# W_conv_out of the gated short convolution: float32 matmuls from the landed weights, or three fp32r products of split parts

## The chip, the cores and the metric

One Trainium2 chip, eight cores. Each core computes 128 of the 1024 rows of the sequence, and the 128 rows before them where the block needs their keys, values and convolution inputs; the cores exchange nothing. The time is that of the slowest core in microseconds of the device, for one execution of the whole block.

## The reference

One decoder block in float32. With `h = RMSNorm(x)` of the middle part:

```python
p = h @ w_in[l]
c0 = 3 * CONV_WIDTH
gb, gc, vc = jnp.split(p[..., :c0], 3, axis=-1)
...
y_conv = (gb * causal_depthwise_conv(gc * vc, conv_w[l])) @ w_conv_out[l]
...
y_attn = sliding_window_attention(q, k, v, sinks[l]) @ w_attn_out[l]
g = jax.nn.sigmoid(h @ w_branch_gate[l] + b_branch_gate[l]).reshape(B, S, N_BRANCHES, D_MODEL)
merged = g[:, :, 0] * y_conv + g[:, :, 1] * y_attn
x = x + merged @ w_out[l]
```

Before and after this part stands a SwiGLU layer (width 1024 to 2816 and back) on the normed `x`, added with weight 1/2.

## The kernel before, in words

**Stages.** All weights come as one stream of pieces of 128 x 1024 float32, and two pieces make a slab, one DMA of 1 MB. The stream is consumed in a fixed order: the first SwiGLU, q, k and v, then 40 pieces of the plan (`CONVP` on: for each of eight channel tiles m the pieces C, v, gate, B, gate), 8 pieces of W_conv_out (`YC`), 8 of W_attn_out (`YA`), 8 of W_out (`OUTP`), and the second SwiGLU. In what follows YC0 to YC7 and YA0 to YA7 are the pieces of two of these stages, and gate 15 is the last piece ahead of YC0.

**Two ways to multiply.** A split piece is rounded by ScalarE to an fp32r copy (`w_hi`, `split_hi`), VectorE subtracts that from the landed piece (`w_lo`, `split_lo`), and TensorE forms three fp32r products of each tile: hi x w_hi, lo x w_hi, hi x w_lo (`products`). A whole piece is not touched by either: TensorE reads the landed buffer with float32 matmuls (`whole_products`), each of which is two instructions in the trace. Whole are the C, v and B pieces and, in the kernel before, the YC pieces.

**Order.** Nothing is scheduled at run time. Each engine has a loop over pieces p, written by hand. At step p ScalarE does `split_hi(p + 4)` and VectorE does `split_lo(p + 3)`, ahead of the other work hooked to p, and each waits in this order for what it needs. The split parts stand in a ring of five (`RING`), so `split_hi` of the n-th split piece waits until the (n-5)-th was multiplied. Work hooked to pieces: attention in four groups g (scores, exps, inverse of the sums, a normalization on GpSimd, `turn_probs`, `weigh`), the convolution (`conv_u`, `tap0`, `conv_taps`), the branch gates (`gate`, `sigmoid`), and later `conv_branch`, `merge`, `turn_merged`.

For group 3, `turn_probs` stands on TensorE just ahead of YC0 and `weigh` just ahead of YC4. On VectorE `inverse(3)` is followed by `conv_u(7)`, `o_lo_part(2)`, `conv_taps(7)`, `gate(3)`, `probs_lo_part(3)` and `o_lo_part(3)`. `turn_merged(0)` stands on TensorE ahead of YA6 and waits for `merge(0)`, which VectorE does after the w_lo of YA7:

```python
if p in (YA - 2, YA):
    conv_branch((p - YA + 2) // 2)
if p == YA + PPC:
    merge(0)
```

**Buffers.** Landed slabs have eight places (`raw`) and from slab 70 on two more (`more`). The queue of SyncE issues a slab when both pieces that were in its place are free: a whole piece when it is multiplied, a split one when its w_lo is made (`raw_free`). The queue works in order, and slab 69 takes the place of YC6 and YC7.

Of the kernel before, what the change touches and what calls it, by code (L numbers as in the profile page):

```python
# [20 lines left out]
P = 128  # L21
# [60 lines left out]
def whole(p):  # L82

    if CONVP <= p < YC:
        return PLAN[p - CONVP][0] != "gate"
    return YC <= p < YA


SPLIT = [p for p in range(PIECES) if not whole(p)]
# [34 lines left out]
def block_program(nc, x_rows, x_t, tiles0, pieces0, slabs, table, vectors, biases, out):  # L124
    with ExitStack() as ctx:
# [3 lines left out]
        def sem(name):  # L129
            return ctx.enter_context(nc.semaphore(name))  # L130
# [8 lines left out]

        with nc.sbuf_tensor("y32", [P, D], F32) as y32:
            pass
        g_hi = sb("g_hi", [P, PART], F32R)
        g_lo = sb("g_lo", [P, PART], F32R)
        O0, M0 = D, 2 * D
        with nc.sbuf_tensor("xt", [P, KT, 2 * P], F32) as xt:
            pass
        with nc.sbuf_tensor("more", [P, MORE, 2 * PIECE], F32) as more:
# [61 lines left out]
            "k_normed", "k_turned", "k_hi_ready", "k_ready"))  # L211
        diag_made, rs_spread, rs2_ready = sem("diag_made"), sem("rs_spread"), sem("rs2_ready")
        h32_ready = sem("h32_ready")
        u_made, tap0_done, y_ready = sem("u_made"), sem("tap0_done"), sem("y_ready")
        scored, shifted, exps_done, probs_turned, probs_hi, probs_ready = (sem(s) for s in (
            "scored", "shifted", "exps_done", "probs_turned", "probs_hi", "probs_ready"))
        inverted, normalized, weighed, o_hi, o_ready = (sem(s) for s in (
# [38 lines left out]
        def raw_piece(p):  # L256
            return raw_slab(p // 2)[:, p % 2 * PIECE:(p % 2 + 1) * PIECE]
# [60 lines left out]
        def _(pe):  # L318
# [25 lines left out]
            def whole_products(p, terms):  # L344
                pe.wait_ge(*landed(p))
                for dst, stationary, moving, first, stop in terms:
                    last = pe.matmul(dst, stationary, moving, start=first, stop=stop)  # L347
                last.then_inc(multiplied, 1)
# [161 lines left out]
            def channels(p, kind, m):  # L510

                b = {"C": 2, "v": 3, "B": 6}[kind]
                if m == 0:
                    pe.wait_ge(*((v_ready, 1) if kind == "B" else (q_squared, 2)))
                elif kind == "B":
                    pe.wait_ge(y_ready, m)
                else:
                    pe.wait_ge(u_made, m)
                raw_w = raw_piece(p)
                whole_products(p, [(bank[:, b, 0:CONV], raw_w[:, k * P:(k + 1) * P], h32[:, k, :],  # L520
                                    k == 0, k == KT - 1) for k in range(KT)])
# [13 lines left out]
                    channels(p, kind, i)  # L535


            for i in range(2 * PPC):
                between(YC + i)
                kk, c, j = i // PPC, i // 2 % 2, i % 2  # L540
                if i == 0:

                    pe.wait_ge(u_made, KT)
                if i == 2:

                    pe.wait_ge(y_ready, KT)
                k0 = 4 * kk + 2 * j
                if c == 0:
                    pe.wait_ge(y_ready, k0 + 2)
                raw_w = raw_piece(YC + i)  # L550
                whole_products(YC + i, [(bank[:, (3, 6)[c], :], y32[:, k * P:(k + 1) * P],
                                         raw_w[:, (k - k0) * N:(k - k0 + 1) * N], k == 0, k == KT - 1)
                                        for k in (k0, k0 + 1)])

            def turn_merged(c):
                pe.wait_ge(merged, c + 1)
# [54 lines left out]
        def _(act):  # L611
# [179 lines left out]
            def tap0(m):  # L791
                act.wait_ge(u_made, m + 1)
                if m >= 2:
                    act.wait_ge(y_ready, m - 1)
                nc.scalar.activation(cv[:, m % 2, 2, 0:P], cv[:, m % 2, 0, 0:P], ACT.Copy,
                                     scale=vec[:, T_TAP + 3 * m:T_TAP + 3 * m + 1]).then_inc(tap0_done, 1)

            def exps(g):
                kv, t0, buf = group(g)
                act.wait_ge(shifted, g + 1)  # L800
                if g:
                    act.wait_ge(probs_turned, g)
                for i in range(4):
                    r = 2 * (t0 + i) + kv
                    nc.scalar.activation(prob[:, i, :],
                                         bank[:, i // 2, i % 2 * 256:(i % 2 + 1) * 256], ACT.Exp,
                                         bias=shift[:, buf, i:i + 1], scale=qk_rs[:, r:r + 1],
                                         accum_out=den[:, buf, i:i + 1])
                nc.scalar.activation(esink[:, buf, :], esink[:, buf, :], ACT.Exp).then_inc(exps_done, 1)
# [33 lines left out]
            for p in range(CONVP, OUTP):  # L843
                if p == CONVP:
                    kv_read()
                split_hi(p + AHEAD)
                if p == CONVP:
                    q_hi_part(1)
                if p == CONVP + 2:
                    square_root(2, 20)  # L850
                if p == TURN_KEYS_AT:
                    k_hi_part()
                if p - 1 in CONV_AT:
                    tap0(CONV_AT[p - 1])
                attention(p)
                if p - 1 in GATE_AT and GATE_AT[p - 1] == 1:

                    act.wait_ge(gate_read, 2)
                    load_bias(1, 6)
                if p in SIGMOID_AT:  # L860
                    sigmoid(SIGMOID_AT[p])
                if p == YA + PPC + 2:
                    merged_hi(0)
# [32 lines left out]
        def _(dve):  # L896
# [195 lines left out]
            def conv_taps(m):  # L1092
                u, y = cv[:, m % 2, 0, :], cv[:, m % 2, 2, 0:P]
                dve.wait_ge(tap0_done, m + 1)
                for k in (1, 2):
                    settle(nc.vector.scalar_tensor_tensor(
                        out=y, in0=u[:, k:k + P], scalar=vec[:, T_TAP + 3 * m + k:T_TAP + 3 * m + k + 1], in1=y,
                        op0=ALU.mult, op1=ALU.add))
                dve.wait_ge(multiplied, AT["B", m] + 1)
                nc.vector.tensor_tensor(y32[:, m * P:(m + 1) * P], bank[:, 6, HALO:CONV], y, ALU.mult)\  # L1100
                  .then_inc(y_ready, 1)

            def maximum(g):
# [77 lines left out]
            for p in range(CONVP, OUTP):  # L1181
                if p == CONVP + 1:
                    kv_sums()
                weights(p)
                if p == CONVP:
                    v_lo_part()
                    q_lo_part(1)
                if p == CONVP + 3:
                    norm_keys()
                if p == TURN_KEYS_AT + 1:  # L1190
                    k_lo_part()
                if p - 1 in CONV_AT:
                    conv_u(CONV_AT[p - 1])
                if p - 1 in TAPS_AT:
                    conv_taps(TAPS_AT[p - 1])
                if p in GATE_AT:
                    gate(GATE_AT[p])
                attention(p)
# [4 lines that stand above are left out]
                if p == YA + PPC + 2:  # L1203
                    merged_lo(0)
# [120 lines left out]
```

## Time and profile before

| what | value |
|---|---|
| median of 3 runs (438.4 to 438.85) | 438.49 us |
| the profiled execution, its own time | 438.75 us |
| span of its slowest core (core 1) | 437.0 us |
| spans of the eight cores | 435.2 to 437.0 us |
| TensorE busy in the span | 419.6 us (96%) |
| VectorE, ScalarE, GpSimd busy | 294.8, 260.1, 9.4 us |

The execution's own time is 1.75 us longer than its slowest core's span: what lies around the first and the last instruction. All rows below are of that core, in microseconds from its first instruction. A matmul's printed duration runs to the modelled end of its results, so the rate of matmuls is read from their starts.

### The profile page before, as it was taken

How to read it: one execution, taken by the hardware profiler on the slowest of the kernel's cores; microseconds unless marked ns; L12 is line 12 of the kernel's file. 1: busy time of each engine (PE TensorE's matmuls, PEld its weight loads, DVE VectorE, ACT ScalarE, POOL GpSimd, SP SyncE). 2: the span in 40 equal slices, each digit the busy share in tenths (PEclk: the TensorE clock that was granted, in tenths of full speed). 3: DMA queues.
4: the chain of work that ended last, by engine and by line, in shares of the span. 5: the costliest groups of instructions: out<-in, count | busy, mean ns of one | idle time of the engine just before them, and what ended most of it. 6: DMA issues, size and time to landing. Idle time of an engine off the chain costs nothing.

```text
span 437.0 us, 5748 instructions; the slowest of 8 cores (435.2 to 437.0 us)
## 1 busy us (share of the span) xinstructions
PE 419.6 (96%) x2090; PEld 348.1 (80%) x2090; DVE 294.8 (67%) x398; ACT 260.1 (60%) x374; POOL 9.4 (2%) x9
## 2 busy tenths in 40 slices
PE   3978999999999999999999999999999999999997
PEld 2756888888888888888799999987588788888885
DVE  2546555555555555545868777585599899999974
ACT  4676444444444433635966453446477998888762
POOL 0000000000000000000000101101000000000000
PEclk9996999999999999999999999999999999999999
DMA  7999996555555545453759899869799999999990
GB/s 197 328 341 340 334 316 202 192 193 192 193 190 185 198 180 202 137 218 136 256 184 303 277 298 295 271 230 292 243 298 335 337 343 346 346 332 347 330 323 33
DMA packets 17549, 112.48 MB, mean 257 GB/s; under 512 B 2032, under 2 KB 3056, under 8 KB 4592
## 3 DMA queue, kind: packets, MB, share of 16 engines
q1 hardware_dynamic: 17232, 111.06, 75.9%
q10 hardware_dynamic: 288, 1.05, 0.7%
q8 instruction: 17, 0.28, 0.2%
q14 instruction: 12, 0.10, 0.1%
HBM read 111.58 MB, written 0.52 MB: 257 GB/s over the span
## 4 chain that ended last, share of the span: by engine, by line
PE 85%; DMA 4%; DVE 3%; ACT 3%; issue 2%; SPq 2%; ACTq 0%; DVEq 0%
PE bank L329 23%; PE bank L330 23%; PE bank L333 23%; PE bank L347 12%; DMA x<-x_rows 4%; PE bank L361 4%; DVE w_lo L911 1%; PE bank L496 1%; ACT prob L631 1%; ACT h L737 0%; DVE h L920 0%; DVE x L992 0%; ACT w_hi L618 0%; SPq L272 0%; PE bank L473 0%
## 5 line engine op out<-in xcount | busy, mean ns | idle before, releaser
L911 DVE TENSOR_TENSOR w_lo<-raw,w_hi 128x1024 fp32r<-128x1024 f32 x158 | 190.8, 1235 | 50.1 <-ACT w_hi L618 48.6
L618 ACT ACTIVATE w_hi<-raw 128x1024 fp32r<-128x1024 f32 x157 | 163.9, 1059 | 93.3 <-PE bank L333 85.5
L329 PE MATMUL bank<-w_hi,h 128*128 128x512 f32 (+1 forms) x328 | 131.4, 403 | 7.8 <-ACT w_hi L667 6.8
L330 PE MATMUL bank<-w_hi,h 128*128 128x512 f32 (+1 forms) x328 | 127.5, 391 | 0.0
L333 PE MATMUL bank<-w_lo,h 128*128 128x512 f32 (+1 forms) x328 | 92.8, 389 | 0.4 <-DVE w_lo L911 0.4
L329 PEld LDWEIGHTS bank<-w_hi,h 128*128 128x128 f32 x328 | 62.8, 192 | 20.6 <-issue 8.9
L333 PEld LDWEIGHTS bank<-w_lo,h 128*128 128x128 f32 x328 | 61.3, 191 | 14.0 <-DVE w_lo L911 1.2
L330 PEld LDWEIGHTS bank<-w_hi,h 128*128 128x128 f32 x328 | 62.9, 192 | 11.2
L329 PE MATMUL bank<-w_hi,g_hi 128*128 128x512 f32 x164 | 64.8, 395 | 0.0
L330 PE MATMUL bank<-w_hi,g_lo 128*128 128x512 f32 x164 | 63.9, 389 | 0.0
L333 PE MATMUL bank<-w_lo,g_hi 128*128 128x512 f32 x164 | 47.0, 389 | 0.0
L347 PEld LDWEIGHTS bank<-h,raw 128*128 128x128 f32 x384 | 45.5, 190 | 1.2
L347 PE MATMUL bank<-h,raw 128*128 128x130 f32 x384 | 46.1, 274 | 0.0
L333 PEld LDWEIGHTS bank<-w_lo,g_hi 128*128 128x128 f32 x164 | 30.8, 188 | 6.5
L329 PEld LDWEIGHTS bank<-w_hi,g_hi 128*128 128x128 f32 x164 | 30.8, 188 | 6.4 <-issue 0.2
L330 PEld LDWEIGHTS bank<-w_hi,g_lo 128*128 128x128 f32 x164 | 30.8, 188 | 6.4 <-issue 0.2
L959 DVE SCALAR_TENSOR_TENSOR hid<-bank,rs,sil 128x256 f32<-128x256 f32 x33 | 14.9, 480 | 19.2 <-ACT sil L648 19.2
L967 DVE TENSOR_TENSOR g_lo<-bank,g_hi 128x512 fp32r<-128x512 f32 (+1 forms) x22 | 12.2, 554 | 19.8 <-ACT g_hi L655 19.8
L648 ACT ACTIVATE sil<-bank,rs 128x256 f32<-128x256 f32 x33 | 14.4, 471 | 17.6 <-PE bank L333 17.6
L911 DVE TENSOR_TENSOR w_lo<-more,w_hi 128x1024 fp32r<-128x1024 f32 x16 | 19.0, 1218 | 1.1 <-ACT w_hi L618 1.1
L618 ACT ACTIVATE w_hi<-more 128x1024 fp32r<-128x1024 f32 x16 | 16.8, 1059 | 4.5 <-DMA more<-w_slabs 2.4
L361 PE MATMUL bank<-cst,hid 128*128 128x128 f32 x74 | 12.4, 280 | 5.0 <-DVE hid L959 5.0
(108 smaller groups left out, 231.4 us busy)
## 6 DMA issues: line engine op xcount, KB each, us to landing
raw<-w_slabs SPq DMA_DIRECT2D x93, 1024.0 KB, 7.9
more<-w_slabs SPq DMA_DIRECT2D x8, 1024.0 KB, 20.2
raw<-w_pieces SPq DMA_DIRECT2D x3, 512.0 KB, 10.2
x<-x_rows SPq DMA_DIRECT2D x2, 512.0 KB, 16.3
x<-biases ACTq DMA_DIRECT2D x2, 512.0 KB, 6.4
xt<-x_t SPq DMA_DIRECT2D x3, 256.0 KB, 8.1
raw<-w_tiles SPq DMA_DIRECT2D x2, 256.0 KB, 4.6
out<-x SPq DMA_DIRECT2D x2, 256.0 KB, 4.3
```

What stands on the lines that cost most here:

```text
L329: pe.matmul(dst, hi, w_hi[:, slot, cols], start=first, stop=False)
L330: pe.matmul(dst, lo, w_hi[:, slot, cols], start=False, stop=False)
L333: last = pe.matmul(dst, hi, w_lo[:, slot, cols], start=False, stop=stop)
L347: last = pe.matmul(dst, stationary, moving, start=first, stop=stop)
L361: return pe.transpose(dst, src, ident)
L496: last = pe.matmul(bank[:, 4, :], val[:, b, kv * P:(kv + 1) * P], probs[:, PT0 + b * N:PT0 + (b + 1) * N], start=b == 0 and probs is g2_hi ...
L618: nc.scalar.activation(w_hi[:, ring(p), :], raw_piece(p), ACT.Copy).then_inc(hi_made, 1)
L631: nc.scalar.activation(scratch, src, ACT.Square, accum_out=ssq[:, stage, hf, b:b + 1])\
L648: nc.scalar.activation(sil[:, c % 2, b * HC:(b + 1) * HC], src, ACT.Silu, scale=rs[:, stage, own:own + 1]).then_inc(silu_done, 1)
L911: nc.vector.tensor_tensor(w_lo[:, ring(p), :], raw_piece(p), w_hi[:, ring(p), :].bitcast(F32), ALU.subtract).then_inc(lo_made, 1)
L959: nc.vector.scalar_tensor_tensor(out=hid[:, c % 2, b * HC:(b + 1) * HC], in0=src, scalar=rs[:, stage, own:own + 1], in1=sil[:, c % 2, b * ...
L967: nc.vector.tensor_tensor(lo[:, start:start + w], bank[:, 4 + c % 2, 0:w], hi[:, start:start + w].bitcast(F32), ALU.subtract).then_inc(hid ...
```

## The change

The YC pieces become split pieces, and the gated convolution's result y, until now a float32 tensor `y32`, becomes a pair of fp32r parts in `g_hi` and `g_lo`, made by two new steps, `conv_hi` (ScalarE) and `conv_lo` (VectorE). The stage YC is then run by `two_panels`, as W_out is. Its last call on TensorE waits for `y_made` where it waited for `y_ready`.

```diff
@@ whole(p)
-    return YC <= p < YA
+    return False
@@ TensorE, channels(p, kind, m)
                 elif kind == "B":
-                    pe.wait_ge(y_ready, m)
+                    pe.wait_ge(y_made, m)
@@ TensorE, the stage YC
-            for i in range(2 * PPC):
+            def conv_branch_waits(i):
                 between(YC + i)
-                kk, c, j = i // PPC, i // 2 % 2, i % 2
                 if i == 0:
                     pe.wait_ge(u_made, KT)
                 if i == 2:
-                    pe.wait_ge(y_ready, KT)
-                k0 = 4 * kk + 2 * j
-                if c == 0:
-                    pe.wait_ge(y_ready, k0 + 2)
-                raw_w = raw_piece(YC + i)
-                whole_products(YC + i, [(bank[:, (3, 6)[c], :], y32[:, k * P:(k + 1) * P],
-                                         raw_w[:, (k - k0) * N:(k - k0 + 1) * N], k == 0, k == KT - 1)
-                                        for k in (k0, k0 + 1)])
+                    pe.wait_ge(y_made, KT)
+
+            two_panels(YC, KT, (3, 6), lambda k, b: tile(Y0, k), lambda k: pe.wait_ge(y_ready, k + 1),
+                       conv_branch_waits)
@@ ScalarE
+            def conv_hi(m):
+                act.wait_ge(y_made, m + 1)
+                nc.scalar.activation(g_hi[:, Y0 + m * P:Y0 + (m + 1) * P], cv[:, m % 2, 2, 0:P], ACT.Copy)\
+                  .then_inc(y_hi, 1)
...
+                if p - 2 in TAPS_AT:
+                    conv_hi(TAPS_AT[p - 2])
@@ VectorE, conv_taps(m) and conv_lo(m)
-                nc.vector.tensor_tensor(y32[:, m * P:(m + 1) * P], bank[:, 6, HALO:CONV], y, ALU.mult)\
+                nc.vector.tensor_tensor(y, bank[:, 6, HALO:CONV], y, ALU.mult).then_inc(y_made, 1)
+
+            def conv_lo(m):
+                dve.wait_ge(y_hi, m + 1)
+                nc.vector.tensor_tensor(g_lo[:, Y0 + m * P:Y0 + (m + 1) * P], cv[:, m % 2, 2, 0:P],
+                                        g_hi[:, Y0 + m * P:Y0 + (m + 1) * P].bitcast(F32), ALU.subtract)\
                   .then_inc(y_ready, 1)
...
+                if p - 3 in TAPS_AT:
+                    conv_lo(TAPS_AT[p - 3])
```

How the instructions stand on VectorE after `inverse(3)`, in the kernel before. L1121 is the end of `inverse(3)`, L1089 and L1090 are `conv_u(7)`, L1135 and L1138 `o_lo_part(2)`, L1096 and L1100 `conv_taps(7)`, L1155 `gate(3)`, L1127 `probs_lo_part(3)`; L911 is a w_lo, here that of YA0.

```order
L1121 RECIPROCAL rden<-den 128x4
L1089 TENSOR_TENSOR cv<-bank,rs 128x130
L1090 TENSOR_TENSOR cv<-bank,cv 128x130
L1135 TENSOR_TENSOR g_lo<-bank,g_hi 64x512
L1138 TENSOR_TENSOR g_lo<-bank,g_lo 64x512
L1096 SCALAR_TENSOR_TENSOR cv<-cv,vec 128x128 x2
L1100 TENSOR_TENSOR y<-bank,cv 128x128
L1155 SCALAR_TENSOR_TENSOR hid<-bank,rs,x 128x512
L1127 TENSOR_TENSOR g_lo<-bank,g_hi 128x512 x2
L911 TENSOR_TENSOR w_lo<-raw,w_hi 128x1024
```

The same place in the changed kernel, from the row behind the end of `inverse(3)` to the row ahead of `probs_lo_part(3)`. The numbers of lines behind the new function are five higher (L1140 is `o_lo_part`, L1160 `gate(3)`), and L1104 is `conv_lo`.

```order
L911 TENSOR_TENSOR w_lo<-raw,w_hi 128x1024
L1089 TENSOR_TENSOR cv<-bank,rs 128x130
L1090 TENSOR_TENSOR cv<-bank,cv 128x130
L1140 TENSOR_TENSOR g_lo<-bank,g_hi 64x512
L1143 TENSOR_TENSOR g_lo<-bank,g_lo 64x512
L911 TENSOR_TENSOR w_lo<-raw,w_hi 128x1024 x2
L1096 SCALAR_TENSOR_TENSOR cv<-cv,vec 128x128 x2
L1100 TENSOR_TENSOR cv<-bank,cv 128x128
L911 TENSOR_TENSOR w_lo<-raw,w_hi 128x1024
L1160 SCALAR_TENSOR_TENSOR hid<-bank,rs,x 128x512
L911 TENSOR_TENSOR w_lo<-raw,w_hi 128x1024
L1104 TENSOR_TENSOR g_lo<-cv,g_hi 128x128
```

Five w_lo (YC0 to YC4) and a `conv_lo` now stand ahead of `probs_lo_part(3)`, the first of them directly behind `inverse(3)`.

VectorE from `probs_lo_part(3)` to `merge(0)` (L1170 and L1173), before. L1135 and L1138 are `o_lo_part(3)`, L1163 is `conv_branch`.

```order
L1127 TENSOR_TENSOR g_lo<-bank,g_hi 128x512 x2
L911 TENSOR_TENSOR w_lo<-raw,w_hi 128x1024
L1135 TENSOR_TENSOR g_lo<-bank,g_hi 64x512
L1138 TENSOR_TENSOR g_lo<-bank,g_lo 64x512
L911 TENSOR_TENSOR w_lo<-raw,w_hi 128x1024
L1163 SCALAR_TENSOR_TENSOR sil<-bank,rs,sil 128x512
L911 TENSOR_TENSOR w_lo<-raw,w_hi 128x1024 x2
L1163 SCALAR_TENSOR_TENSOR sil<-bank,rs,sil 128x512
L911 TENSOR_TENSOR w_lo<-raw,w_hi 128x1024 x4
L1170 TENSOR_TENSOR hid<-bank,hid 128x512
L1173 TENSOR_TENSOR hid<-hid,sil 128x512
```

And in the changed kernel:

```order
L1132 TENSOR_TENSOR g_lo<-bank,g_hi 128x512 x2
L911 TENSOR_TENSOR w_lo<-raw,w_hi 128x1024 x4
L1140 TENSOR_TENSOR g_lo<-bank,g_hi 64x512
L1143 TENSOR_TENSOR g_lo<-bank,g_lo 64x512
L911 TENSOR_TENSOR w_lo<-raw,w_hi 128x1024
L1168 SCALAR_TENSOR_TENSOR sil<-bank,rs,sil 128x512
L911 TENSOR_TENSOR w_lo<-raw,w_hi 128x1024 x2
L1168 SCALAR_TENSOR_TENSOR sil<-bank,rs,sil 128x512
L911 TENSOR_TENSOR w_lo<-raw,w_hi 128x1024 x4
L1175 TENSOR_TENSOR hid<-bank,hid 128x512
L1178 TENSOR_TENSOR hid<-hid,sil 128x512
```

Three w_lo (YC5 to YC7) are added between `probs_lo_part(3)` and `o_lo_part(3)`; from there to `merge(0)` the order is as it was.

ScalarE from the last exponential of group 3 (L809, before) to `probs_hi_part(3)` (L816). L822 is `o_hi_part(2)`, L795 `tap0(7)`, L836 the sigmoids of the gates, L618 a w_hi:

```order
L809 ACTIVATE esink<-esink 128x4
L822 ACTIVATE g_hi<-bank 64x512
L795 ACTIVATE cv<-cv,vec 128x128
L836 ACT_TABLE_LOAD
L836 ACTIVATE sil<-sil 128x512 x2
L836 ACTIVATE hid<-hid 128x512
L816 ACTIVATE g_hi<-bank 128x512 x2
```

And in the changed kernel, where the lines of ScalarE have numbers seven lower up to `tap0` (L611, L788) and two lower from `exps` on (L807, L820, L834):

```order
L807 ACTIVATE esink<-esink 128x4
L611 ACTIVATE w_hi<-raw 128x1024
L820 ACTIVATE g_hi<-bank 64x512
L611 ACTIVATE w_hi<-raw 128x1024
L788 ACTIVATE cv<-cv,vec 128x128
L834 ACT_TABLE_LOAD
L834 ACTIVATE sil<-sil 128x512
L611 ACTIVATE w_hi<-raw 128x1024
L834 ACTIVATE sil<-sil 128x512
L611 ACTIVATE w_hi<-raw 128x1024
L834 ACTIVATE hid<-hid 128x512
L611 ACTIVATE w_hi<-raw 128x1024
```

Five w_hi (YC0 to YC4) stand between the last exponential and `conv_hi(7)`, the first of them directly behind the exponentials.

## Rows read from the trace of the kernel before

**Rows 1.** The page: busy times, the chain's engines, two groups of instructions.
```profile
PE 419.6 (96%) x2090; PEld 348.1 (80%) x2090; DVE 294.8 (67%) x398; ACT 260.1 (60%) x374; POOL 9.4 (2%) x9
...
PE 85%; DMA 4%; DVE 3%; ACT 3%; issue 2%; SPq 2%; ACTq 0%; DVEq 0%
...
L618 ACT ACTIVATE w_hi<-raw 128x1024 fp32r<-128x1024 f32 x157 | 163.9, 1059 | 93.3 <-PE bank L333 85.5
```

**Rows 2.** Timeline of TensorE: start, duration, engine, line, instruction, count.
```profile
300.38 1.03 PE L361 MATMUL bank<-cst,prob 128*128 128x128 f32 x8
301.25 7.03 PE L347 MATMUL bank<-raw,y 128*128 128x512 f32 x16
...
317.28 0.39 PE L329 MATMUL bank<-w_hi,g_hi 128*128 128x512 f32 x1
...
318.64 0.39 PE L329 MATMUL bank<-w_hi,g_hi 128*128 128x512 f32 x1
...
324.08 0.60 PE L361 MATMUL bank<-cst,hid 128*128 128x128 f32 x4
```

**Rows 3.** Timeline of GpSimd and of VectorE at group 2's normalization, and at group 3's.
```profile
278.89 1.89 POOL L309 TENSOR_TENSOR prob<-prob,rden 128x1024 f32<-128x1024 f32 x1 [14.73 <-DVE rden L1121]
296.16 1.89 POOL L309 TENSOR_TENSOR prob<-prob,rden 128x1024 f32<-128x1024 f32 x1 [15.37 <-DVE rden L1121]
...
279.38 2.48 DVE L911 TENSOR_TENSOR w_lo<-raw,w_hi 128x1024 fp32r<-128x1024 f32 x1 [0.57 <-ACT w_hi L618]
```

**Rows 4.** Timeline of ScalarE behind the exponentials of group 3.
```profile
295.46 0.21 ACT L809 ACTIVATE esink<-esink 128x4 f32<-128x4 f32 x1
...
296.74 0.41 ACT L795 ACTIVATE cv<-cv,vec 128x128 f32<-128x128 f32 x1 [0.60 <-DVE cv L1090]
297.17 1.28 ACT L836 ACT_TABLE_LOAD   x1
298.46 1.15 ACT L836 ACTIVATE sil<-sil 128x512 f32<-128x512 f32 x2
```

**Rows 5.** Timeline of VectorE from `conv_u(7)` to `merge(0)`, and its busy time there.
```profile
296.08 0.30 DVE L1089 TENSOR_TENSOR cv<-bank,rs 128x130 f32<-128x130 f32 x1
...
297.95 0.73 DVE L1096 SCALAR_TENSOR_TENSOR cv<-cv,vec 128x128 f32<-128x128 f32 x2
299.27 0.29 DVE L1100 TENSOR_TENSOR y<-bank,cv 128x128 f32<-128x128 f32 x1 [0.60 <-PE bank L347]
300.58 0.75 DVE L1155 SCALAR_TENSOR_TENSOR hid<-bank,rs,x 128x512 f32<-128x512 f32 x1 [1.02 <-PE bank L333]
302.08 1.29 DVE L1127 TENSOR_TENSOR g_lo<-bank,g_hi 128x512 fp32r<-128x512 f32 x2 [0.75 <-ACT g_hi L816]
...
309.86 0.69 DVE L1135 TENSOR_TENSOR g_lo<-bank,g_hi 64x512 fp32r<-64x512 f32 x1 [4.61 <-ACT g_hi L822]
...
311.31 1.23 DVE L911 TENSOR_TENSOR w_lo<-raw,w_hi 128x1024 fp32r<-128x1024 f32 x1
...
313.34 2.35 DVE L911 TENSOR_TENSOR w_lo<-raw,w_hi 128x1024 fp32r<-128x1024 f32 x2
...
322.50 0.68 DVE L1170 TENSOR_TENSOR hid<-bank,hid 128x512 f32<-128x512 f32 x1
323.22 0.69 DVE L1173 TENSOR_TENSOR hid<-hid,sil 128x512 f32<-128x512 f32 x1
```

**Rows 6.** A stretch: PE, PEld, DVE, ACT, POOL busy, TensorE's granted clock, DMA share, GB/s.
```profile
296.08:322.50 26.42, 26.42 (x102) 16.93 (x101) 17.14 (x23) 14.53 (x19) 1.89 (x1) 1.00 0.86 278
```

**Rows 7.** Last stretch: timeline of ScalarE, then of VectorE.
```profile
424.83 2.01 ACT L618 ACTIVATE w_hi<-more 128x1024 fp32r<-128x1024 f32 x2 [1.45 <-DMA more<-w_slabs]
...
433.75 0.69 DVE L992 SCALAR_TENSOR_TENSOR x<-bank,x 128x512 f32<-128x512 f32 x1 [3.00 <-PE bank L333]
```

**Rows 8.** Stretches near the start, same columns.
```profile
30.00:34.00 4.00, 0.00 (x0) 0.00 (x0) 1.08 (x6) 3.86 (x7) 0.00 (x0) 0.84 1.01 333
...
36.00:40.00 4.00, 4.00 (x12) 3.05 (x11) 2.62 (x3) 1.33 (x2) 0.00 (x0) 0.56 0.99 326
```

More of the change, by code:

```diff
@@ L138, in block_program @@
         h = sb("h", [P, KT, 2, 2 * P], F32R)
-        with nc.sbuf_tensor("y32", [P, D], F32) as y32:
-            pass
         g_hi = sb("g_hi", [P, PART], F32R)
         g_lo = sb("g_lo", [P, PART], F32R)
-        O0, M0 = D, 2 * D
+        Y0, O0, M0 = (i * D for i in range(3))
         with nc.sbuf_tensor("xt", [P, KT, 2 * P], F32) as xt:
@@ L213, in block_program @@
         h32_ready = sem("h32_ready")
-        u_made, tap0_done, y_ready = sem("u_made"), sem("tap0_done"), sem("y_ready")
+        u_made, tap0_done, y_made, y_hi, y_ready = (sem(s) for s in ("u_made", "tap0_done", "y_made", "y_hi", "y_ready"))
         scored, shifted, exps_done, probs_turned, probs_hi, probs_ready = (sem(s) for s in (
```

## The prediction

> **What bounds the kernel now.** The page comes first. TensorE is busy 96% of the span and holds 85% of the chain of waits, DMA 4%, VectorE and ScalarE 3% each [rows 1]. So a change pays through TensorE's queue, as long as its operands come in time. TensorE's timeline then shows the stage that is changed: `turn_probs(3)` at 300.38, YC0 at 301.25 and the transposes of `turn_merged(0)` at 324.08, with no idle time printed between them [rows 2]. VectorE's timeline shows the second thing to see. `merge(0)` is done at 323.22 + 0.69 = 323.91, only 0.17 us before TensorE reaches the transposes that need it, and from 296.08 to 322.50 VectorE is busy 17.14 of 26.42 us, which leaves 9.28 us [rows 5, 6].
>
> **What TensorE saves.** Six fp32r matmuls of a piece take 318.64 - 317.28 = 1.36 us, so 0.227 each. From 301.25 to 324.08 are 22.83 us: `weigh(3)` and the six pieces YA0 to YA5 are 40 fp32r matmuls of that width, 9.08 us, which leaves 13.75 us for the 32 instructions of the 16 float32 matmuls (0.43 each). The change puts 48 fp32r matmuls there, 48 x 0.227 = 10.9 us. TensorE would save **2.84 us** [rows 2], if it never waited.
>
> **What VectorE and ScalarE get.** Eight w_hi of 1.06 us on ScalarE and eight w_lo on VectorE. A w_lo takes 1.23 alone, two 2.35, and the next instruction starts about 0.09 before the end printed for the last: 1.14 us in a row [rows 1, 5]. Then eight `conv_hi` and eight `conv_lo` of 128 x 128. The trace has no such instruction; the nearest is the multiply of the same width, 0.29 us [rows 5], which keeps the engine some 0.2. Bounds are nothing (all hidden) and 0.3 each. Most fall beside idle time. One delays `conv_u(6)`, and behind it in turn `tap0(6)`, the w_hi of the last gate piece, the scores' maxima and the exponentials of group 3; I count 0.2 us for it, so that the sums are inverted 0.2 later.
>
> **The chain on VectorE.** The w_lo of YC0 now stands directly behind `inverse(3)`. Its w_hi starts where the exponentials end, 295.46 + 0.10 + 0.2 = 295.76, and is done at 296.82 [rows 1, 4]. But from 296.16 + 0.2 = 296.36 to 298.25 GpSimd runs the normalization. In group 2 the same order stands in the trace: GpSimd from 278.89 to 280.78, a w_lo that starts at 279.38 in between and takes 2.48 in place of 1.23, ending 1.08 behind GpSimd [rows 3]. So it did not share, it waited. I take the same here: end at 298.25 + 1.08 = 299.33, next instruction at 299.25. The Trainium skill says it so (SBUF — State Buffer, Who interferes with whom): a VectorE instruction with both inputs in SBUF and a GpSimd instruction that reads SBUF contend, and the second to issue blocks fully until the first finishes. By that rule the sum is the one here; by a free port it would be the first rival below.
>
> Behind it, with distances between starts from [rows 4, 5]:
> - `conv_u(7)` and `o_lo_part(2)` 1.87 (297.95 - 296.08). The end lets `turn_probs(3)` start: 299.25 + 1.87 + 0.08 = 301.20, with 0.06 for a semaphore 301.26 in place of 300.38. **TensorE waits 0.88.**
> - The w_lo of YC1 1.14. Then a wait for the w_hi of YC2: on ScalarE `tap0(7)` starts behind `conv_u(7)`, whose two instructions are 0.29 and 0.30 long with 0.04 between, at 299.94. From `tap0(7)` to the table load are 0.43 (297.17 - 296.74), from there to the sigmoid 1.29 (298.46 - 297.17), the sigmoid 0.54 (1.15 for two less 0.61), so that w_hi runs from about 302.2 to 303.26, while VectorE would be there at 302.26. Wait 1.05.
> - The w_lo of YC2 1.14, `conv_taps(7)` 0.97: y_made 8 at 299.25 + 6.17 + 0.08 = 305.50. TensorE does `turn_probs(3)` in 0.87 (301.25 - 300.38) and YC0 and YC1 in 2.73, and is there at 304.86. **It waits 0.70.**
> - w_lo of YC3 1.14, `gate(3)` 0.67, w_lo of YC4 1.14, `conv_lo(7)` 0.21, `probs_lo_part(3)` 1.21: probs_ready 8 at 299.25 + 10.54 + 0.08 = 309.87. TensorE is at `weigh(3)` at 305.56 + 2.73 = 308.29. **It waits 1.64.**
> - w_lo of YC5 to YC7 and YA0 4.56, `o_lo_part(3)` 1.37, w_lo 1.14, `conv_branch` 0.67, two w_lo 2.28, `conv_branch` 0.67, four w_lo 4.56, `merge(0)` 1.41. Sum from 299.25: 27.20, so `merged` at 326.45. TensorE has `weigh(3)` (0.91) and ten pieces behind 309.93, 13.64 us, and is there at 324.48. **It waits 2.03.**
>
> The four waits are 5.25, less 2.84 saved: 2.41, and the transposes start at 326.51 in place of 324.08. A second count agrees. VectorE's idle time in the stretch is 9.28. Put into it are eight w_lo (9.12), 1.2 of blocking, the 1.05 wait, 0.2 for `conv_lo(7)`, and the late start of 0.2: 11.8, so 2.5 too much.
>
> **Behind that place** the order on all engines is the old one, and VectorE stands against TensorE as before (0.06 to spare in place of 0.17), so the delay is carried to the end, with up to 0.1 more. The buffers of the YC slabs are now free at the w_lo, not at the product: slab 69 may be issued when the w_lo of YC7 is made, near 313. The last stretch shows ScalarE waiting up to 1.45 us for a DMA, but TensorE works through to the last addition at 433.75 [rows 7]. So earlier slabs gain nothing, and protect the later end. Cost zero; without that cover the last slabs would be short by at most that 1.45.
>
> **Sum.** +2.4 us. The profiled execution took 438.75 for a span of 437.0, and would take 441.15; the median of the runs is 0.26 lower, 438.49, which gives **440.9 us**.
>
> **The rivals.**
> - *The port is free, or the w_lo of YC0 comes clear of GpSimd.* It would end at 296.88 + 1.23 and all behind it comes 1.2 earlier: +1.2, 439.7. Against it stands the row of group 2, with the same order and nearly the same distances [rows 3]. The point is whether its w_hi is done before 298.25; it is by 1.4 us. Chance 0.12, with partial cases down to 439.
> - *The backlog is absorbed, faster.* VectorE is busy only 65% of the stretch and its largest idle time is 4.61 us in one piece, ahead of `o_lo_part(3)` [rows 5, 6]. If the w_lo fell into that idle time alone, TensorE would keep its 2.84: 435.65. It decides at 9.4 us added to the stretch: below, nothing is lost; to keep all it must be below 6.6, since TensorE comes that much sooner. Eight w_lo alone are 9.1, against it. Some 0.1 for this, of which 0.03 ends within 0.2% of before.
> - *The split does not fit TensorE's rate.* If fp32r matmuls on `g_hi` ran slower than those of YA do, the saving falls; but YA has the same form and source [rows 2]. Not counted apart.
> - *The clock falls.* From 30 to 34 TensorE did nothing, and the granted clock was 0.84 there and 0.56 from 36 to 40, near the lower level of 1.2 GHz, with TensorE busy all 4.00 us [rows 8]. If four waits of 0.7 to 2.0 us did the same once, for a stretch of that kind from 34 to 40, some 5 busy us did half the work: 2.6 lost, so 443.5. The waits here are each far shorter than that one. The Trainium skill (TensorE: Matmul & The Clock Gate, A second HAM failure mode) tells of short idle times between groups of matmuls that make the clock fall and rise. Chance 0.05. That other waits grow by 0.5 to 1.5 us, as that for W_out's last w_lo, is another 0.07.
>
> **How the numbers follow.** Forecast near 440.9 (own range 440.1 to 441.7): 0.66. Port free: 0.12. Absorbed: 0.10. Clock or further waits: 0.12. The range of 8 in 10 is 438.7 to 442.2; it leaves out most of the absorbed case and the clock. What this measurement can tell from no change is 0.2%, 0.9 us. Faster 0.07; within, 0.10 (0.03 of the absorbed case, 0.04 of a partly free port and 0.03 for errors of the chain); slower 0.83.
>
> **What would show it.** TensorE: 48 matmuls of L327, L328 and L331 for the YC pieces, six in 1.36 us; idle time ahead of `turn_probs(3)`, inside the YC stage, ahead of `weigh(3)` and of `turn_merged(0)`, released by VectorE, about 5 us in all. VectorE: a w_lo of 2.4 us beside GpSimd's last normalization, then hardly idle up to `merge(0)`. SyncE: slabs 66 to 71 issued up to 3 us earlier. I am wrong if that w_lo takes 1.23, if VectorE idles more than 1.5 us between it and `merge(0)`, or if TensorE regains time behind 326.

## The result: 3.9 us slower, and the profile after

The changed kernel takes 442.38 us (median of 8 runs, 441.97 to 442.72) against 438.52 for the kernel before (8 runs, 438.23 to 438.89): ratio 1.0087, interval 1.0076 to 1.0098. That is +3.9 us where +2.4 was forecast, and 0.2 us above the upper end of the range. The profiled execution took 442.63 us for a span of 440.8 on its slowest core, core 2.

The page of the changed kernel answers [rows 1]: busy time by engine, the engines of the chain of waits, and the granted clock in 40 slices.

```profile
PE 420.3 (95%) x2106; PEld 351.9 (80%) x2106; DVE 308.2 (70%) x414; ACT 270.6 (61%) x390; POOL 9.4 (2%) x9
...
PE 80%; DVE 6%; DMA 4%; issue 4%; ACT 4%; SPq 2%; ACTq 0%; DVEq 0%
...
PEclk9997999999999999999999999999989999999999
```

VectorE has twice the share of the chain that it had, TensorE five points less. The clock row has a second dip, three quarters of the way along (slices 30 and 31, about 320 to 341 us). The first is near the start of the kernel. The second was not there before:

```profile
PEclk9996999999999999999999999999999999999999
```

The same stretch as in [rows 3, 5] on VectorE, core 2:

```profile
295.87 0.18 DVE L1126 RECIPROCAL rden<-den 128x4 f32<-128x4 f32 x1
296.62 2.48 DVE L911 TENSOR_TENSOR w_lo<-raw,w_hi 128x1024 fp32r<-128x1024 f32 x1 [0.57 <-ACT w_hi L611]
299.02 0.28 DVE L1089 TENSOR_TENSOR cv<-bank,rs 128x130 f32<-128x130 f32 x1
...
302.99 1.23 DVE L911 TENSOR_TENSOR w_lo<-raw,w_hi 128x1024 fp32r<-128x1024 f32 x1 [0.91 <-ACT w_hi L611]
...
308.04 0.28 DVE L1104 TENSOR_TENSOR g_lo<-cv,g_hi 128x128 fp32r<-128x128 f32 x1
308.24 1.28 DVE L1132 TENSOR_TENSOR g_lo<-bank,g_hi 128x512 fp32r<-128x512 f32 x2
309.44 4.62 DVE L911 TENSOR_TENSOR w_lo<-raw,w_hi 128x1024 fp32r<-128x1024 f32 x4
...
325.52 0.69 DVE L1178 TENSOR_TENSOR hid<-hid,sil 128x512 f32<-128x512 f32 x1
```

and GpSimd's normalization beside it:

```profile
296.13 1.90 POOL L307 TENSOR_TENSOR prob<-prob,rden 128x1024 f32<-128x1024 f32 x1 [15.58 <-DVE rden L1126]
```

The w_lo of YC0 takes 2.48 us in place of 1.23, ending 1.07 behind GpSimd (296.13 + 1.90 = 298.03, 296.62 + 2.48 = 299.10). From the row behind it at 299.02 to the end of `merge(0)` at 325.52 + 0.69 = 326.21 are 27.19 us. TensorE, core 2, waits at four places:

```profile
301.09 1.06 PE L359 MATMUL bank<-cst,prob 128*128 128x128 f32 x8 [0.79 <-DVE g_lo L1143]
...
305.25 0.50 PE L327 MATMUL bank<-w_hi,g_hi 128*128 128x512 f32 x1 [0.33 <-DVE cv L1100]
...
309.58 0.50 PE L494 MATMUL bank<-g_hi,val 128*128 128x512 f32 x1 [1.31 <-DVE g_lo L1132]
310.61 0.39 PE L327 MATMUL bank<-w_hi,g_hi 128*128 128x512 f32 x1
...
311.98 0.39 PE L327 MATMUL bank<-w_hi,g_hi 128*128 128x512 f32 x1
...
323.76 0.61 PE L331 MATMUL bank<-w_lo,g_hi 128*128 128x512 f32 x2
326.27 1.06 PE L359 MATMUL bank<-cst,hid 128*128 128x128 f32 x4 [1.89 <-DVE hid L1178]
```

The idle time that is printed runs from the modelled end of the last matmul. Counted from starts, as the prediction counts, the last wait is 326.27 - (323.76 + 2 x 0.227) = 2.06 us.

The stretch from the row behind the blocked w_lo to the start of `merge(0)`, in the columns of [rows 6]: VectorE is now busy 24.73 of 25.88 us, where it was busy 17.14 of 26.42, and TensorE 23.01 where it worked throughout.

```profile
298.94:324.82 25.88, 23.01 (x102) 17.86 (x101) 24.73 (x32) 22.18 (x27) 0.00 (x0) 1.00 0.97 301
```

So far this is the forecast. What it did not hold is in the rows by core (us from first to last instruction, mean granted clock of TensorE). Before:

```profile
core 0: 435.3 us, clock 0.996
core 1: 437.0 us, clock 0.992
...
core 7: 436.7 us, clock 0.991
```

with the other five between 435.2 and 435.9 at 0.996. After:

```profile
core 0: 440.7 us, clock 0.988
core 1: 438.0 us, clock 0.995
core 2: 440.8 us, clock 0.988
core 3: 440.7 us, clock 0.988
core 4: 438.9 us, clock 0.992
core 5: 437.6 us, clock 0.996
core 6: 440.6 us, clock 0.988
core 7: 437.8 us, clock 0.995
```

No core of before is at 0.988. Four are now, and they alone set the time. On core 0 and core 4 `merge(0)`'s second instruction starts at 325.33 and 325.23, and TensorE waits for it 1.88 and 1.89 us. These are the 4 us behind that wait, core 0 first (columns of [rows 6]; the sixth is the granted clock):

```profile
326.00:330.00 4.00, 3.93 (x12) 3.20 (x13) 4.00 (x5) 1.00 (x2) 0.00 (x0) 0.57 1.00 289
326.00:330.00 4.00, 4.00 (x20) 3.39 (x21) 4.00 (x5) 2.19 (x3) 0.00 (x0) 1.00 1.05 360
```

Core 0 gets 12 matmuls done where core 4 gets 20: near the lower level of 1.2 GHz instead of 2.4. Eight matmuls of 0.227 are 1.8 us, and 440.7 - 438.9 is 1.8 us.

The time from the start of these transposes to the end of the span shows what the fall costs on each core. On the four cores with the low clock it is 114.4 to 114.6 us (core 0: 440.7 - 326.07), on the other four 112.9 to 113.0. In the kernel before it is 112.8 to 112.9. So behind the wait nothing but the fall costs more than 0.3 us.

At the end of the kernel the rows answer [rows 7]. Slab 66 is issued at 302.15 where it was at 304.93, slab 70 at 313.38 where it was at 316.52, and ScalarE, which waited up to 1.45 us for a DMA in [rows 7], now waits 0.30 us for TensorE.

```profile
428.12 1.06 ACT L611 ACTIVATE w_hi<-more 128x1024 fp32r<-128x1024 f32 x1 [0.30 <-PE bank L331]
...
437.58 0.69 DVE L992 SCALAR_TENSOR_TENSOR x<-bank,x 128x512 f32<-128x512 f32 x1 [4.42 <-PE bank L331]
```

**How the experiments are compared.** In nearly all executions of the experiments, of every kernel, the cores of one or both dies (cores 0 to 3, 4 to 7) had a granted clock of about 0.93 or less in the mean and took some 20 us or more longer, so each kernel's time is read from its other cores (0.985 or more, the comparable cores). They are sorted by their mean clock, over all executions of up to 466 us. Spans in us: number of cores, then lowest, median, highest.

| kernel | clock 0.996 | 0.992 | 0.988 |
|---|---|---|---|
| before | 63: 432.9, 435.4, 436.6 | 67: 435.4, 436.5, 437.5 | none |
| after | 52: 437.3, 438.0, 438.8 | 27: 437.1, 438.8, 439.9 | 23: 440.1, 440.6, 441.1 |
| fill | 22: 436.9, 437.8, 438.6 | 18: 437.7, 438.9, 439.9 | none |
| late | 13: 436.9, 437.5, 438.2 | 7: 438.5, 438.9, 439.7 | 20: 439.4, 440.0, 440.9 |
| port | 8: 435.7, 436.2, 436.6 | 14: 436.5, 437.1, 437.7 | none |
| port and fill | 13: 435.5, 436.2, 436.9 | 5: 436.4, 437.0, 437.9 | none |
| four whole | 42: 432.7, 434.0, 434.7 | 32: 433.8, 434.9, 435.6 | none |
| two whole | 33: 432.1, 433.6, 434.6 | 19: 434.2, 434.8, 435.2 | none |

The table leaves out the 22 executions of 470 us and more. Their comparable cores change no median by more than 0.1 us: 18 more of fill, none at 0.988; 6 more of late, three at 0.988; 6 more of two whole, none at 0.988; and 2 of before, at 0.986 with 438.1 and 438.3 us, both in one execution of 497.8 us of which no trace was kept.

In the trace of the kernel before, the two cores at 0.992 have a longer low stretch at the start than the others: on core 1 the clock is 0.68, 0.50, 0.50 and 0.61 in the four windows of 2 us from 32 to 40, on core 0 it is low in two of them (0.59, 0.55). In the others a core can also come to 0.992 by a fall behind `turn_merged(0)` instead; on every core at 0.988 that was traced there is both. So a class is not a count of falls, and where falls are counted below, that is done in the traces.

### The profile page after: what moved, and what is told of

It is laid out like the page before. It is cut to its first block, busy times and chain, and to the rows that moved or that the text cites. A ratio compares the mean times of both kernels' runs of the same rounds, so it can differ in the third digit from the quotient of the medians.

```text
span 440.8 us, 5828 instructions; the slowest of 8 cores (437.6 to 440.8 us)
## 1 busy us (share of the span) xinstructions
PE 420.3 (95%) x2106; PEld 351.9 (80%) x2106; DVE 308.2 (70%) x414; ACT 270.6 (61%) x390; POOL 9.4 (2%) x9
## 3 DMA queue, kind: packets, MB, share of 16 engines
q10 hardware_dynamic: 288, 1.05, 0.6%
## 4 chain that ended last, share of the span: by engine, by line
PE 80%; DVE 6%; DMA 4%; issue 4%; ACT 4%; SPq 2%; ACTq 0%; DVEq 0%
PE bank L327 22%; PE bank L331 22%; PE bank L328 22%; PE bank L345 8%; DMA x<-x_rows 4%; PE bank L359 3%; DVE w_lo L911 3%; ACT w_hi L611 1%; ACT prob L803 1%; ACT prob L624 1%; ACT h L730 0%; PE bank L494 0%; DVE x L992 0%; PE bank L471 0%; PE bank L470 0%
## 5 line engine op out<-in xcount | busy, mean ns | idle before, releaser
L911 DVE TENSOR_TENSOR w_lo<-raw,w_hi 128x1024 fp32r<-128x1024 f32 x166 | 201.5, 1241 | 49.9 <-ACT w_hi L611 46.0
L611 ACT ACTIVATE w_hi<-raw 128x1024 fp32r<-128x1024 f32 x165 | 172.7, 1059 | 91.9 <-PE bank L331 86.9
L327 PE MATMUL bank<-w_hi,g_hi 128*128 128x512 f32 x180 | 71.4, 397 | 0.3 <-DVE cv L1100 0.3
L328 PE MATMUL bank<-w_hi,g_lo 128*128 128x512 f32 x180 | 70.6, 392 | 0.0
L331 PE MATMUL bank<-w_lo,g_hi 128*128 128x512 f32 x180 | 52.4, 392 | 0.0
L327 PEld LDWEIGHTS bank<-w_hi,g_hi 128*128 128x128 f32 x180 | 34.2, 190 | 7.7 <-DVE cv L1100 0.8
L331 PEld LDWEIGHTS bank<-w_lo,g_hi 128*128 128x128 f32 x180 | 34.1, 189 | 7.3
L328 PEld LDWEIGHTS bank<-w_hi,g_lo 128*128 128x128 f32 x180 | 34.1, 190 | 6.9
L911 DVE TENSOR_TENSOR w_lo<-more,w_hi 128x1024 fp32r<-128x1024 f32 x16 | 19.2, 1219 | 0.3
L611 ACT ACTIVATE w_hi<-more 128x1024 fp32r<-128x1024 f32 x16 | 17.0, 1063 | 3.3 <-PE bank L331 3.3
```

The costliest lines, as they stand in the source:

```text
L327: pe.matmul(dst, hi, w_hi[:, slot, cols], start=first, stop=False)
L328: pe.matmul(dst, lo, w_hi[:, slot, cols], start=False, stop=False)
L331: last = pe.matmul(dst, hi, w_lo[:, slot, cols], start=False, stop=stop)
L611: nc.scalar.activation(w_hi[:, ring(p), :], raw_piece(p), ACT.Copy).then_inc(hi_made, 1)
L911: nc.vector.tensor_tensor(w_lo[:, ring(p), :], raw_piece(p), w_hi[:, ring(p), :].bitcast(F32), ALU.subtract).then_inc(lo_made, 1)
```

## The experiments

**Theories.** The letters are those of the expectations. All take the delay of VectorE's chain, +2.4, as given and ask for the rest. A: the wait at `turn_merged(0)` also costs clock. It lets the granted clock fall right behind it on some cores, and the slowest core sets the time. B: the low clock is a bystander, and the slow cores are slow for another cause. C: the extra time is VectorE's backlog, lost elsewhere behind 326 (slabs, other waits). D, for experiment 5: the split products are slow in themselves. In the last expectation of experiment 2, whose kernel has no backlog, C stands for the length of the wait and nothing else.

**1. Cover the wait.** The changed kernel with eight matmuls of no use ahead of `turn_merged(0)`, in the time in which TensorE waits. They write an accumulation bank that is free then.

```diff
@@ TensorE, turn_merged(c)
+            if c == 0:
+                pe.wait_ge(gate_read, 4)
+                for _ in range(8):
+                    pe.matmul(bank[:, 7, :], ident_r[:, :], mask_r[:, :], start=True, stop=True)
```

> The changed kernel with eight spare fp32r matmuls (128x512, into bank 7, which nothing reads) put ahead of the wait for merge(0); the output is unchanged. VectorE's chain is not touched, so merged comes at the same time. Theory A (the clock falls on some cores after TensorE's wait of 2.27 us there, and costs half of a 3.4 us stretch): with TensorE busy for 1.8 of those 2.27 us the granted clock stays 1.00 at that place on every core, all cores need 437.6 to 439, and the time is 442.4 - 1.7 = 440.7. Theory B (the clock is a bystander, the cores of 440.7 us differ for another cause, as the DMA at the start): the time stays 442.4. Theory C (VectorE's backlog costs more than 2.4 us behind that place): stays 442.4 as well, with all cores later behind 326.

> The changed kernel with eight spare fp32r matmuls ahead of the wait for merge(0), in a second set of runs: in the first, every core of the kernel before was itself disturbed in part, and only single cores could be compared (none of this kernel's undisturbed cores was above 439.2 us or below a clock of 0.991, against 440.7 and 0.988 with the change alone). Theory A, the clock's fall behind that wait costs 1.7 us: 440.7. Theories B and C: 442.4.

> The changed kernel with eight spare matmuls ahead of the wait for merge(0), looked at for whole executions whose cores are all undisturbed. Theory A (clock): 440.8, and no core below a mean clock of 0.991. Theory C (the backlog costs it all): 442.4.

Measured: of 40 cores none is at 0.988, where 23 of 102 of the changed kernel are; the highest span is 439.9 against 441.1, and at 0.996 and 0.992 nothing changes (437.8 and 438.9 against 438.0 and 438.8). The trace of core 0 of the first, with the matmuls that fill the wait and the 4 us behind it:

```profile
323.99 1.98 PE L552 MATMUL bank<-mask_r,ident_r 128*128 128x512 f32 x8
326.05 0.66 PE L359 MATMUL bank<-cst,hid 128*128 128x128 f32 x4
...
325.00:329.00 4.00, 3.92 (x20) 2.99 (x19) 3.97 (x6) 1.73 (x3) 0.00 (x0) 1.00 0.97 348
```

The transposes start as late as in the changed kernel (326.05), but at full clock, on each of the six comparable cores of the three profiled executions. The other cores of these executions can be looked at too where their clock is back at 1.00 ahead of this place: on none of these 14 does it fall either. The medians of all executions in these three runs, 462.28, 462.77 and 478.78 against 460.22, 460.39 and 460.07, are set by the other cores and say nothing on this. In no execution of this kernel were all eight cores comparable, so the gain in the kernel's time, about 1.7 by the cores, was not measured as a whole. B and C would have the 0.988 cores stay; A has them gone, and they are. The changed kernel itself was not run in these three sets of runs. The kernel of experiment 2 was, on the same two chips, and there the clock fell on both.

**2. Only the wait, in the kernel before.** Three subtractions more on VectorE ahead of `merge(0)`, their result not used again. All YC pieces stay float32 and nothing else is changed.

```diff
@@ VectorE, ahead of merge(0), kernel before
+            for _ in range(3):
+                settle(nc.vector.tensor_tensor(g_lo[:, M0:M0 + N], bank[:, 7, :],
+                                               g_hi[:, M0:M0 + N].bitcast(F32), ALU.subtract))
```

> The kernel before the change with three spare 128x512 subtractions of VectorE (into a part of g_lo that merged_lo overwrites) ahead of merge(0); the output is unchanged. It makes one wait of about 2.1 us on TensorE at turn_merged(0), and no other. If such a wait alone makes the clock fall on some cores: 438.5 + 2.2 + 1.7 = 442.4, with a granted clock near 0.55 behind 326 on these cores. If it takes the four waits together: 438.5 + 2.2 = 440.7 and a clock of 1.00 on all cores.

> The kernel before with three spare subtractions on VectorE ahead of merge(0), in a second set of runs. In the first, three of the undisturbed cores showed 437 to 438.5 and 0.992 to 0.995, and others 439.6 to 440.7 and 0.987. So one wait of 2.1 us is enough: 438.5 + 2.2 for the wait + 1.7 for the clock = 442.4. If it needs more than one wait after all: 440.7.

> The kernel before with a wait of 2.1 us made at turn_merged(0). Theory A: whole executions of 442.2 to 442.5, 2.2 for the wait and 1.7 for the clock, since one of eight cores nearly always has both low stretches; single cores at 437.4 (0.996), 439.0 (0.992) and 440.0 to 440.7 (0.988) as before. Theory C: 440.7.

Measured: 20 of 40 cores at 0.988 with 440.0, where the kernel before has none in 130 (23 of 46 against 2 of 132 with the executions that the table leaves out). Core 7 of the first shows the wait and the low clock, with windows ahead of it and behind:

```profile
326.16 0.66 PE L361 MATMUL bank<-cst,hid 128*128 128x128 f32 x4 [1.89 <-DVE hid L1173]
...
322.00:326.00 4.00, 2.27 (x11) 1.53 (x9) 3.86 (x6) 2.83 (x3) 0.00 (x0) 1.00 0.96 305
326.00:330.00 4.00, 3.84 (x13) 3.12 (x14) 4.00 (x5) 1.35 (x2) 0.00 (x0) 0.62 1.04 338
```

Core 1 of the same execution has that wait too and stays at full clock:

```profile
325.00:329.00 4.00, 4.00 (x19) 3.29 (x18) 3.97 (x6) 2.69 (x3) 0.00 (x0) 1.00 1.02 330
```

One wait of 1.9 us, with none of the split's other work, is enough, and no other of the four waits is needed. It costs the delay (+2.1 at 0.996: 437.5 against 435.4) and, on a core where the clock falls, more: cores 0 and 1 (no fall) ended at 438.5 and 437.3, core 7 and core 6 (fall) at 440.7 and 439.7. The medians of all executions were 462.09, 464.87 and 462.74; the 442.2 to 442.5 expected for a whole execution could not be tested, as none had all eight cores comparable. In the profiled executions the clock fell on 6 of the 8 comparable cores, and on 2 of the 16 others.

**3. The changed kernel again.** 

> The changed kernel itself beside the others. Theory A: cores whose clock falls behind the wait for merge(0) show a mean clock of 0.988 and about 440.6 us, the rest 438.0 (0.996) or 438.8 (0.992), as in the first runs of it.

Its one execution with all eight cores comparable took 442.42 us, as in the first result. In the profiled one core 4 fell without a long low stretch at the start, and ended at 439.6; cores 0, 1 and 5, alike but for the fall, at 438.0. That is a second price of the fall, 1.6 us. Over both profiled executions the clock fell on 6 of 14 comparable cores, and on none of the 2 others.

**4. The port.** The w_lo of YC0 is made behind `conv_u(7)` and its neighbours, clear of GpSimd, with that of YC1. All else is the changed kernel.

```diff
@@ VectorE, the loop over pieces
-            weights(p)
+            if p != YC - AHEAD + 1:
+                weights(p)
@@ behind attention(p)
+            if p == YC - AHEAD + 1:
+                weights(p)
```

> The changed kernel with one move: VectorE makes the w_lo of YC0 behind o_lo_part(2) and no longer directly behind inverse(3), so that it stands clear of GpSimd's last normalization. If that normalization blocks it (2.48 in place of 1.23), VectorE's chain up to merge(0) is shorter by the 1.2 us, and by what the w_hi of YC2 no longer waits; turn_probs(3) no longer waits on TensorE. Replaying the chain gives 1.7 us less: 440.7 if the clock still falls at the wait for merge(0), which stays about 2 us, and 439.0 if it does not. Rival (the length of that w_lo comes from something else than GpSimd): it keeps 2.4 us in its new place, and the time stays within 0.3 of 442.4.

> All eight pieces split, with the w_lo of YC0 behind o_lo_part(2) and eight spare matmuls ahead of the wait for merge(0). Both causes known so far are taken away, the blocking and the clock; what stays is VectorE's backlog at weigh(3) and merge(0). By the replayed chain +0.6 against before: 439.1, where the move alone gave cores of 436.2 at a clock of 0.996 (435.3 before). If the backlog were the smaller part, it would be at or below 438.5.

Measured: at 0.996 the port kernel stands 0.8 above before, the changed kernel 2.6; at 0.992 0.6 against 2.3. Out of GpSimd's way the two w_lo take 2.35 us together, from a row on core 1, and `merge(0)`'s second instruction starts at 322.84 in place of 324.22:

```profile
297.51 2.35 DVE L911 TENSOR_TENSOR w_lo<-raw,w_hi 128x1024 fp32r<-128x1024 f32 x2
...
322.84 0.69 DVE L1178 TENSOR_TENSOR hid<-hid,sil 128x512 f32<-128x512 f32 x1
```

Counted from the end of `inverse(3)` (its last row starts at 294.57 in the changed kernel and at 294.95 here) it comes 1.76 us earlier, where 1.7 was expected. This is more than the 1.25 us of blocking: the wait of VectorE for the w_hi of YC2 went from 0.91 to 0.45 with it. So of the +2.6, 1.8 hang on where one w_lo stands. The wait at `turn_merged(0)` stayed. None of the 22 comparable cores is at 0.988, and on the four that were traced the clock does not fall. On the other die of the same execution it does, behind the same wait, on cores 5, 6 and 7. First the wait on core 1, then that of core 5 with a window ahead of it and the 4 us behind:

```profile
323.59 0.66 PE L359 MATMUL bank<-cst,hid 128*128 128x128 f32 x4 [1.90 <-DVE hid L1178]
...
345.30 0.88 PE L359 MATMUL bank<-cst,hid 128*128 128x128 f32 x4 [1.90 <-DVE hid L1178]
...
341.00:343.00 2.00, 2.00 (x10) 1.67 (x9) 2.00 (x3) 1.70 (x2) 0.00 (x0) 1.00 1.09 352
345.30:349.30 4.00, 4.00 (x13) 3.28 (x14) 3.95 (x4) 1.06 (x2) 0.00 (x0) 0.57 1.00 346
```

From these transposes to the end core 5 needs 459.7 - 345.30 = 114.4 us, and core 4, where the clock stays, 457.5 - 344.53 = 113.0. So the port kernel is not free of the fall, and A holds for it as well. Filling the wait as well changes nothing more on the comparable cores (436.2 and 437.0), and of the eight cores traced, of both dies, the clock falls on none. The one execution of the two edits together with all eight cores comparable took 438.85 us (439.1 expected), against 438.55 to 438.81 for the kernel before.

**When the wait ends.** Of the 48 traced cores with the bare wait of 1.9 us (changed kernel, experiments 2 and 4) the clock fell on 17, and on each of them the time from the transposes to the end is 114.3 to 114.8 us, on the other 31 it is 112.9 to 113.3. Sorted by the moment at which the transposes start, from the core's own first instruction, it fell on none of 8 cores before 324.9, on 6 of 12 from 324.9 to 326.0, on all 6 from 326.0 to 326.6, on 5 of 8 from 344.3 to 346.5 and on none of 14 behind that. So it is not chance alone, and the cores that are late already are hit most in the changed kernel. That the moment decides was not tested by moving the wait alone.

**5. Split fewer pieces.** If VectorE has too little room for eight w_lo, then four or six should keep part of TensorE's saving without the backlog. Pieces YC0 to YC3 stay float32 from the landed buffer ("four whole"), or YC0 and YC2 alone ("two whole"); their y stays in a small `y32`, and only the other m get `conv_hi` and `conv_lo`.

```diff
 def whole(p):
-    return False
+    return YC <= p < YA and (p - YC) in YC_WHOLE     # (0, 1, 2, 3), or (0, 2)
@@ TensorE, the stage YC, for a piece in YC_WHOLE
+    raw_w = raw_piece(YC + i)
+    whole_products(YC + i, [(bank[:, (3, 6)[c], :], y32[:, k * P:(k + 1) * P],
+                             raw_w[:, (k - k0) * N:(k - k0 + 1) * N], k == 0, k == KT - 1)
+                            for k in (k0, k0 + 1)])
```

Four whole:

> Half of the change: YC0 to YC3 and y of the channel tiles 0 to 3 stay float32, YC4 to YC7 and y of the tiles 4 to 7 are split. TensorE saves half, 1.42 us. VectorE gets four w_lo (4.6 us) and one conv_lo ahead of merge(0), against 9.28 us of idle time less the 1.42, and none of them beside GpSimd's normalization. If what cost the time is VectorE running out of idle time, nothing waits here and the time is 438.5 - 1.4 = 437.1. If the split products or their operands are slow in themselves (theory D), it is half of the whole loss: 440.5.

> Half of the change (YC4 to YC7 and y of the channel tiles 4 to 7 split, the rest float32), in a second set of runs. In the first its undisturbed cores took 433.8 to 435.3 us, those of the kernel before 434.7 to 437.2. VectorE's idle time as the cause: 437.1, 1.4 less than before, no wait on TensorE. Slow split products: 440.5.

> Four of the eight pieces split, beside the form with six. 438.5 - 1.4 = 437.1, a ratio of 0.9968, if TensorE's saving of 0.355 us per piece is all that changes.

Two whole:

> Three quarters of the change: YC0, YC2 and y of the channel tiles 0 and 1 stay float32, six pieces are split. TensorE saves 2.13 us. VectorE gets six w_lo, 6.84 us, and one conv_lo ahead of merge(0), against 9.28 us of idle time less the 2.13 by which TensorE comes sooner: 7.15. If the account by idle time holds, this is about the most that fits: nothing or up to 0.3 us is waited for, 436.4 to 436.7. If the backlog already waits at weigh(3) or at merge(0), 437 or more, and more than half of the cores would show it ahead of these two.

> Six of the eight pieces split, third time of measuring this form of the change. In its first runs nothing was waited for between 290 and 324, and undisturbed cores at a mean clock of 0.996 took 433.4 us in the median, against 435.3 of the kernel before. So 438.5 - 1.9 = 436.6 for the slowest core, a ratio of 0.9957; were the six w_lo too many, it would be 437.1 or more.

> Six of eight pieces split: 436.6 in whole undisturbed executions (438.5 less 1.9), as against 437.14 for the one such execution with four split.

Measured: both are faster than the kernel before on every kind of core. Four whole: 1.4 at 0.996, 1.6 at 0.992; medians of all executions in the same sets of runs 458.77, 459.01 and 458.22 against 460.22, 460.39 and 459.87, so 1.4 to 1.7 less; its one execution with all eight cores comparable took 437.14 us (437.1 expected) against 438.55 to 438.81. That speaks against D, by which it would be 440.5. Two whole: 1.8 and 1.7, and by medians 458.48, 457.65 and 458.48 against 460.39, 459.87 and 460.07, 1.6 to 2.2 less. No execution of it had all eight cores comparable, so the 436.6 expected for a whole one stays untested. The trace of two whole, core 0: busy times in about the stretch of [rows 6], the second instruction of `merge(0)`, and TensorE up to the transposes.

```profile
296.00:322.00 26.00, 25.89 (x119) 20.08 (x118) 25.08 (x30) 21.90 (x26) 0.30 (x1) 1.00 0.98 312
...
319.54 0.69 DVE L1203 TENSOR_TENSOR hid<-hid,sil 128x512 f32<-128x512 f32 x1
...
319.56 0.61 PE L335 MATMUL bank<-w_lo,g_hi 128*128 128x512 f32 x2
320.29 0.66 PE L363 MATMUL bank<-cst,hid 128*128 128x128 f32 x4
```

VectorE is all but full (25.08 of 26.00 us), and TensorE does 119 matmul instructions in the time in which core 0 of the kernel before does 98. It is late by a little: it would be ready for the transposes at 319.56 + 2 x 0.227 = 320.01, but `merge(0)` ends at 319.54 + 0.69 = 320.23, and they start at 320.29. This wait of about 0.28 us is too short for the trace to print as idle, and it is most of what is missing between the 2.13 us that six pieces save and the 1.8 measured; up to 0.3 was expected. The dearest w_lo, that of YC0 beside GpSimd, is among the two left out. So six split pieces just about fit, eight do not.

## Why the prediction was wrong

- **TensorE's saving** (forecast 2.84, six fp32r matmuls in 1.36): six take 311.98 - 310.61 = 1.37 us. Right.
- **The w_lo of YC0 is blocked by GpSimd** (2.48, ending 1.08 behind it): 2.48, and 1.07 behind. Right; experiment 4 removes it. The rule of the Trainium skill (SBUF — State Buffer, Who interferes with whom), that the second of two such instructions blocks until the first is done, agrees with this trace: 1.25 us lost on an instruction of 1.23.
- **The chain to `merge(0)`**: 27.20 forecast, 27.19 on cores 1 and 2. Inside it the wait for the w_hi of YC2 is 0.91, not 1.05, and `conv_lo` keeps VectorE 0.20.
- **The waits**: 0.88, 0.70, 1.64 and 2.03 forecast, 0.79, 0.33, 1.31 and 1.89 printed. Counted from starts, as forecast, the last is 2.06. By pairs of core classes the delay is +2.6 at 0.996 and, with the wait filled, +2.4 at 0.992 (438.9 against 436.5). The forecast of +2.4 was right for this part, and by its own chain: it is not luck.
- **Earlier slabs, no cost at the end**: slabs 66 to 70 come some 3 us earlier, and ScalarE's wait for a DMA is gone without a gain, as TensorE works to the end. Right; from the transposes to the end the cores without a fall need 112.9 to 113.1 us against 112.8 to 112.9 before.
- **The step that failed: "The clock falls", chance 0.05, since "the waits here are each far shorter than that one".** The idle time of four us near the start [rows 8] was taken as the measure of what it needs, without a row that shows a shorter wait to be harmless. A single wait of 1.9 us at full load before and behind was enough on 6 of the 16 profiled cores of the changed kernel, on 8 of 24 where it was added alone, and on 3 of 8 of the port kernel. Its price was set at 2.6 and is 1.5 to 1.8: the clock is low in two windows of 2 us (0.59 and 0.55 from 326 to 330 on core 0), where it is in four near the start on the slowest core of before. Second, the chance was asked of one core, while the time is that of the slowest of eight. Had each core a chance of four in ten on its own, at least one of eight would fall in 98 of 100 executions, and in this kernel the cores that are late already are hit most: those at 0.988. The sum is then 438.5 + 2.4 + 1.7 = 442.6, against 442.38 measured.

The rivals: the port was not free (experiment 4 gives what it would have been by cores, +0.8 where +1.2 was worked out). The backlog was not absorbed for eight pieces; for six it is, but for 0.28 us. Theories B, C and D have nothing left to explain: on cores where the clock did not fall the difference is that of `merge(0)`, within 0.3 us.

What stays open: why the clock falls on some cores and not on others behind the same wait. The moment at which the wait ends sorts them in part, but it was not tried to move the wait in time alone. And the whole-kernel gain of the filled wait was seen only core by core.

## What to carry to other kernels

Count the work that a change puts on an engine against its idle time between two deadlines, by pieces: here six w_lo just about fit and gain 1.8 us on the cores that can be compared, eight cost 3.9. Look at what runs on GpSimd where a VectorE instruction with both inputs in SBUF is put; here the place of one of them is worth 1.8 us. A wait of 1.9 us put on TensorE costs its length and, on some cores, 1.5 to 1.8 us more by the clock, and with eight cores the unlucky ones give the time; if it can't be removed, matmuls of no use in it kept the clock here.

## What was not expected of the hardware

- A wait of 1.9 us between full stretches drops the granted clock to 0.57 over the next 4 us (20 matmuls become 12), on 17 of 48 traced cores. The Trainium skill (TensorE: Matmul & The Clock Gate, A second HAM failure mode) tells of short idle times between groups of matmuls that make the clock fall; here one was enough.
- The low stretch at the start differs between cores of one execution, and with it the span: 432.7 to 434.2 us on the comparable cores at 0.995 or more against 435.2 on the one at 0.992, in one execution of four whole. In two profiled executions one core had no low stretch there at all (mean clock 0.999).
- Filling TensorE's wait with eight 128 x 512 fp32r matmuls costs nothing: 437.8 against 438.0 us at 0.996.
